# First chunk's gate sums formed in the last attention iteration, down weights partly loaded with a cast, row stores on ScalarE's queue

## What was changed

Three things are done. (1) The 16 gate sums of the first 512 tokens are formed in iteration 5, one for each block, in bank 7; ScalarE copies each to a float32 buffer, and it is stored to memory (glog) and loaded back for the first mixing chunk, where the sigmoid reads it from SBUF. The gate weights are copied as bf16 to memory ahead of that, in iteration 4. In the first chunk TensorE then has the GLU and the branch products only. The loads of three of the four kernel maps move to GpSimd's queue, those of the output weights and the first norm's weights to other places of the queue. (2) Of the down weights, blocks 14 to 21 are still copied in iteration 4; blocks 0 to 13 are loaded straight from the float32 weights with a cast, in seven transfers on GpSimd's queue after the last mixing addition. (3) The rows of h are stored from ScalarE's queue, behind ScalarE's cast of the row, and x rows 14 and 15 are loaded from that queue.

```diff
@@ -56,7 +56,7 @@
     x_d = din("x", [S_LEN, D])
     w_qkv_d = din("w_qkv", [6, 128, NKT, 768])
     w_u_d = din("w_u", [128, NKT, 512])
-    w_gate_d = din("w_gate", [8, 128, NKT, 2, 128])
+    w_gate_d = din("w_gate", [8, 128, 2, NKT, 128])
     ident_d = din("ident", [128, 128])
     cos_d = din("cosT", [128, S_LEN])
     sin_d = din("sinT", [128, S_LEN])
...
@@ -78,10 +78,11 @@
     mscr = nc.dram_tensor("mscr", [4, 128, 5, 2048], BF16, kind="Internal").ap()
     escr = nc.dram_tensor("escr", [4, 128, 3, 512], F32, kind="Internal").ap()
 
-    gtb = nc.dram_tensor("gtb", [8, 128, NKT, 2, 128], BF16, kind="Internal").ap()
+    gtb = nc.dram_tensor("gtb", [8, 128, 2, NKT, 128], BF16, kind="Internal").ap()
+    glog = nc.dram_tensor("glog", [8, 128, 2, 512], F32, kind="Internal").ap()
     ffb = nc.dram_tensor("ffb", [11, 128, NKT, 2, 256], BF16, kind="Internal").ap()
     brb = nc.dram_tensor("brb", [128, 20, 1024], BF16, kind="Internal").ap()
-    fdb = nc.dram_tensor("fdb", [128, 22, D], BF16, kind="Internal").ap()
+    fdb = nc.dram_tensor("fdb", [128, 8, D], BF16, kind="Internal").ap()
     kscr = nc.dram_tensor("kscr", [32, 16, KROW], BF16, kind="Internal").ap()
 
 
...
@@ -176,8 +177,11 @@
     Wsb = at("Wsb", A0 + 38400, [128, 4, 1024], BF16)
     Wo = at("Wo", A0 + 40448, [128, 8, 1024], BF16)
     MX = [at("MX%d" % i, A0 + o, [128, 8, 512], BF16) for i, o in enumerate((18432, 22016))]
-    WG = [at("WG%d" % i, A0 + o, [128, NKT, 2, 128], BF16)
-          for i, o in enumerate((20480, 36352, 37376, 9216, 10240, 11264))]
+
+    WG, GL = ([at("%s%d" % (nm, i), A0 + o, shape, dt) for i, o in enumerate((20480, 36352, 37376, 9216, 10240, 11264))]
+              for nm, shape, dt in (("WG", [128, 2, NKT, 128], BF16), ("GL", [128, 2, 512], F32)))
+    GH = [at("GH%d" % i, A0 + o, [128, NKT, 128], BF16) for i, o in enumerate((7168, 7680, 3584))]
+    GS = [at("GS%d" % i, A0 + 18432 + 512 * i, [128, 512], F32) for i in range(2)]
     NWG = 6
     GT = [[at("GT%d%d" % (i, b), A0 + 35328 + 512 * i + 256 * b, [128, 512], BF16) for b in range(2)] for i in range(2)]
     TM = [[at("TM%d%d" % (i, b), A0 + (33792 + 1024 * i + 512 * b - 512 if i + b else 29184), [128, 512], F32)
...
@@ -394,6 +399,8 @@
                 e.wait_ge(d_es[i], 32)
         tc, pr = divmod(m, 2)
         csl = slice(tc * 512, (tc + 1) * 512)
+        if (hq, m) == (1, 6):
+            e.wait_ge(p_gate, 16)
         e.wait_ge(a_nexp, 8 * hq + m + 1)
         for i in range(2):
             e.tensor_tensor(out=attnT[64 * i:64 * i + 64, tc, 2 * hq + pr, :], in0=ACC[0:64, 2 * pr + i, csl],
...
@@ -618,6 +625,8 @@
     def x_rows(j):
         if j in (10, 11):
             return XK[j - 10], d_xk[j - 10], 16
+        if j >= 14:
+            return XJ[j - 14], d_xh[j - 14], 16
         return XJ[j % 2], d_xj[j % 2], 16 * (j // 2 + (1 if j < 10 else 0))
 
     def ln_stats(e, c):
...
@@ -780,6 +789,8 @@
                     values(e, it, bi - 1)
                 elif it:
                     values(e, it - 1, 15)
+                if it == 5:
+                    gate_unit(e, bi)
         values(e, 5, 15)
         for q in range(4):
             chunk_outputs(e, q)
...
@@ -955,6 +966,17 @@
         chunk_inputs(3)
 
 
+
+    def gate_unit(e, u):
+        e.wait_ge(d_gh[u % 3], 16 * (u // 3 + 1))
+        if u:
+            e.wait_ge(a_gst, u)
+        else:
+            e.wait_ge(a_vev, 48)
+        for kt in range(NKT):
+            ins = e.matmul(PS[7], lhsT=GH[u % 3][:, kt, :], rhs=xT[:, kt, 0:512], start=(kt == 0), stop=(kt == NKT - 1))
+        ins.then_inc(p_gate, 1)
+
     def chunk_states(e, h):
         q = h // 2
         if h % 2 == 0:
...
@@ -1006,6 +1028,8 @@
     def turn_outputs(e, q):
         e.wait_ge(a_gel, 4 * (q + 1))
         e.wait_ge(v_gen, V["yg", q - 1] if q else V["bm", 7])
+        if q == 0:
+            e.wait_ge(a_gst, 16)
         for hb in range(2):
             pst = PS[6 + hb].bitcast(BF16)
             for i in range(8):
...
@@ -1033,17 +1057,17 @@
                     ins.then_inc(p_glu, 1)
             for dt in range(8):
                 n = tc * 8 + dt
-                if n < 8:
-                    e.wait_ge(d_wgf[n % NWG], 16 * (n // NWG + 1))
-                else:
-                    e.wait_ge(d_wg[n % NWG], 16 * (n // NWG - (1 if n % NWG < 2 else 0)))
-                for br in range(2):
+                if tc:
+                    e.wait_ge(d_wg[n % NWG], 16 * ((n - 8) // NWG + 1))
+                for br in range(2 if tc else 0):
                     if tc >= 3 and dt == 0:
                         e.wait_ge(v_ht, 4 * (tc - 2))
-                    if 2 * n + br >= 2:
+                    if n == 8:
+                        e.wait_ge(v_acc, 96)
+                    else:
                         e.wait_ge(a_gate, 2 * n + br - 1)
                     for kt in range(NKT):
-                        ins = e.matmul(PS[4 + br], lhsT=WG[n % NWG][:, kt, br, :], rhs=xT[:, kt, csl],
+                        ins = e.matmul(PS[4 + br], lhsT=WG[n % NWG][:, br, kt, :], rhs=xT[:, kt, csl],
                                        start=(kt == 0), stop=(kt == NKT - 1))
                     ins.then_inc(p_gate, 1)
                 if dt < 2:
...
@@ -1138,7 +1162,7 @@
                         if jj == 0 and nh == 0 and f in (0, 20, 21):
                             e.wait_ge(v_at, 22 * qt + max(f + 1, 20))
                         if j == 0 and nh == 0 and f in (0, 14):
-                            e.wait_ge(d_wdn, 16 if f == 0 else 32)
+                            e.wait_ge(*((d_wda, 16 * 7) if f == 0 else (d_wdn, 16)))
                         ins = e.matmul(PS[4 + nh], lhsT=AT[:, f, jj * 128:(jj + 1) * 128],
                                        rhs=Wdn[:, f, nh * 512:(nh + 1) * 512], start=(f == 0), stop=(f == 21))
                     ins.then_inc(p_dn, 1)
...
@@ -1151,6 +1175,8 @@
                 exponential(e, it, bi)
                 vals = [u - 16 for u in units(bi) if u >= 16] if it < 5 else []
                 norms = NORM_LN.get((it, bi), ())
+                if it == 5 and bi:
+                    gate_out(e, bi - 1)
                 for m in norms:
                     norm_ln(e, it // 5, m)
                 for bp in vals[:1]:
@@ -1169,6 +1195,7 @@
                                  bias=math.pi / 2).then_inc(a_ec, 1)
                     e.wait_ge(a_ec, 3 * q + 3)
                     e.dma_start(out=escr[q], in_=ec[:]).then_inc(d_es[q % 2], 16)
+        gate_out(e, 15)
         for q in range(4):
             gelu(e, q)
         for m in range(6, 8):
...
@@ -1187,6 +1214,14 @@
                      in_=PSALL[:, 0:4, 0:nk * 128].rearrange("p h (k q) -> p h k q", k=nk),
                      func=AF.Exp, scale=0.125).then_inc(a_exp, 1)
 
+
+    def gate_out(e, u):
+        e.wait_ge(p_gate, u + 1)
+        if u == 0:
+            e.wait_ge(g_q, 48)
+        if u >= 2:
+            e.wait_ge(d_gst[u % 2], 16 * (u // 2))
+        e.activation(out=GS[u % 2][:], in_=PS[7], func=AF.Copy).then_inc(a_gst, 1)
 
     def norm_ln(e, hq, m):
         tc, pr = divmod(m, 2)
...
@@ -1288,6 +1323,9 @@
         for bank in range(4):
             g0 = 4 * (bank // 2) + bank % 2
             e.wait_ge(p_y, 4 * q + bank + 1)
+            if q == 0 and bank == 0:
+                for i in range(2):
+                    e.wait_ge(d_gst[i], 128)
             if q >= 2 and bank == 0:
                 e.wait_ge(p_yt, 2 * (q - 1))
             e.activation(out=Ytok[q % 2][:].rearrange("p t (g h) -> p g t h", g=8)[:, g0:g0 + 3:2, :, :],
@@ -1308,6 +1346,8 @@
         if c:
             e.wait_ge(p_ht, 4 * c + i - 3)
         e.activation(out=HB[i][:], in_=HT1[i][:], func=AF.Copy).then_inc(a_hb, 1)
+        j = 4 * c + i
+        e.dma_start(out=hscr[j * 128:(j + 1) * 128, :], in_=HT1[i][:]).then_inc(d_hs[i], 16)
 
     def act_mix(e):
         for tc in range(4):
...
@@ -1322,10 +1362,13 @@
             for dt in range(8):
                 n = tc * 8 + dt
                 for br in range(2):
-                    e.wait_ge(p_gate, 2 * n + br + 1)
+                    if tc:
+                        e.wait_ge(p_gate, 2 * n + br + 1)
+                    else:
+                        e.wait_ge(d_gl[n % NWG], 16 * (n // NWG + 1))
                     if n >= 2:
                         e.wait_ge(v_ms, n - 1)
-                    e.activation(out=GT[br][n % 2][:], in_=PS[4 + br], func=AF.Sigmoid,
+                    e.activation(out=GT[br][n % 2][:], in_=PS[4 + br] if tc else GL[n % NWG][:, br, :], func=AF.Sigmoid,
                                  bias=bgate[:, br * 8 + dt:br * 8 + dt + 1]).then_inc(a_gate, 1)
                 if tc >= 2:
                     c = tc - 2
...
@@ -1352,6 +1395,10 @@
                         ln_norm(e, c, s - 1)
                     if 5 <= s < 9:
                         ln_cast(e, c, s - 5)
+                if qt == 0 and f == 9:
+                    for j in range(14, 16):
```

(147 more changed lines are left out.)

## The computation

```python
proj = x @ w_in                      # q | k | v (3 groups x 8 heads x 64) | u (512) | gate logits (2 x 1024)
attn = merged dilated attention of three groups          # 2048 x 512
y_s  = s5_ssm(u, ...)                                    # 2048 x 512
glu  = gelu(y_s) @ w_glu
y_ssm = (glu[..., :512] * sigmoid(glu[..., 512:])) @ w_ssm_br
y_attn = attn @ w_attn_br
gates = sigmoid(gate_logits + b_gate)
mixed = gates[..., 0, :] * y_attn + gates[..., 1, :] * y_ssm
h = layer_norm(ALPHA * x + mixed @ w_out, ln1_g, ln1_b)
ff = (silu(h @ w_ff_gate) * (h @ w_ff_up)) @ w_ff_down   # inner width 2816
out = layer_norm(ALPHA * h + ff, ln2_g, ln2_b)
```

## Baseline

| | before |
|---|---|
| median of 3 runs | 1267.51 us (1267.24 to 1272.29) |
| profiled execution, its own time | 1264.71 us |
| span of the slowest core in it | 1262.8 us |
| TensorE (PE) busy | 1161.1 us, 92% |
| VectorE (DVE) busy | 695.0 us, 55% |
| ScalarE (ACT) busy | 389.1 us, 31% |
| GpSimd (POOL) busy | 318.5 us, 25% |
| chain that ended last | PE 80%, DVE 8%, issue 5%, DMA 3%, ACT 3% |

### One profiled run, no edit

How to read it: one execution, slowest core, us unless ns; L and a number is a source line. 1 busy time by engine, 2 the same in 40 slices (tenths; PEclk the granted TensorE clock), 3 DMA queues, 4 the chain that set the end, 5 groups by cost and what they waited for, 6 DMA issues and landing times.

```text
span 1262.8 us, 20699 instructions; the slowest of 8 cores (1254.3 to 1262.8 us)
## 1 busy us (share of the span) xinstructions
PE 1161.1 (92%) x7496; PEld 601.2 (48%) x7496; DVE 695.0 (55%) x980; ACT 389.1 (31%) x516; POOL 318.5 (25%) x337
## 2 busy tenths in 40 slices
PE   4799889898999954799999999999999999999997
PEld 3564364555575543444444444444444444444443
DVE  5797957687867579732254645472521352153125
ACT  4562343344432243532215153332021111101110
POOL 4203644355554332122215253330000000000000
PEclk9899999998999955899999999999999999999999
DMA  9936989996768962797225328675264136216102
GB/s 160 174 120 153 123 162 122 130 158 79 99 87 118 133 226 70 210 220 243 101 100 201 132 95 300 222 247 188 84 250 151 49 137 228 103 67 233 35 17 84
DMA packets 49442, 183.48 MB, mean 145 GB/s; under 512 B 5728, under 2 KB 20832, under 8 KB 39904
## 3 DMA queue, kind: packets, MB, share of 16 engines
q0 software_dynamic: 12544, 58.23, 28.7%
q1 hardware_dynamic: 36224, 120.78, 28.3%
q10 hardware_dynamic: 576, 3.15, 0.7%
HBM read 192.68 MB, written 57.66 MB: 198 GB/s over the span
## 4 chain that ended last, share of the span: by engine, by line
PE 80%; DVE 8%; issue 5%; DMA 3%; ACT 3%; POOL 0%; DVEq 0%; ACTq 0%; POOLq 0%; SPq 0%
PE ps L1121 24%; PE ps L1142 12%; PE ps L823 9%; PE ps L1046 9%; PE ps L874 7%; PE ps L1088 4%; PE ps L841 3%; PE ps L929 2%; PE ps L1056 2%; PE ps L1061 2%; DVE BM L415 2%; PE ps L860 2%; PE ps L1031 2%; DMA xin<-x 1%; DMA WB<-w_qkv 1%
## 5 line engine op out<-in xcount | busy, mean ns | idle before, releaser
L1121 PE MATMUL ps<-xT,WF 128*128 128x512 bf16 x1408 | 304.7, 379 | 0.0
L1121 PEld LDWEIGHTS ps<-xT,WF 128*128 128x128 bf16 x1408 | 137.7, 98 | 165.6
L823 PE MATMUL ps<-xT,WB 128*128 128x512 bf16 x768 | 180.7, 382 | 10.3 <-DVE RC L350 5.0
L744 DVE TENSOR_TENSOR AT<-ps,SG 128x512 bf16<-128x512 f32 x88 | 60.9, 692 | 209.1 <-PE ps L1121 204.2
L1142 PE MATMUL ps<-Wdn,AT 128*128 128x512 bf16 x704 | 152.6, 379 | 0.0
L1446 POOL TENSOR_SCALAR_AFFINE_SELECT PB<-PB 128x512 bf16<-128x512 bf16 x150 | 102.2, 701 | 122.1 <-ACT PB L1186 122.1
L1186 ACT ACTIVATE PB<-ps 128x1024 bf16<-128x1024 f32 (+1 forms) x96 | 80.2, 835 | 136.6 <-PE ps L841 135.3
L1346 ACT ACTIVATE SG<-ps 128x512 f32<-128x512 f32 x88 | 52.6, 598 | 225.5 <-PE ps L1121 221.9
L1046 PE MATMUL ps<-xT,WG 128*128 128x512 bf16 x512 | 115.7, 379 | 0.0
L823 PEld LDWEIGHTS ps<-xT,WB 128*128 128x128 bf16 x768 | 70.8, 98 | 91.5 <-issue 19.8
L1142 PEld LDWEIGHTS ps<-Wdn,AT 128*128 128x128 bf16 x704 | 68.8, 98 | 83.1 <-issue 0.2
(11 more groups left out here) (158 smaller groups left out, 1353.6 us busy)
## 6 DMA issues: line engine op xcount, KB each, us to landing
WF<-ffb SPq DMA_DIRECT2D x44, 1024.0 KB, 8.1
WG<-gtb SPq DMA_DIRECT2D x24, 512.0 KB, 3.5
ffb<-w_ff POOLq DMA_DIRECT2D x11, 1024.0 KB, 43.5
hscr<-HT POOLq DMA_DIRECT2D x16, 512.0 KB, 5.1
XJ<-hscr SPq DMA_DIRECT2D x16, 512.0 KB, 4.2
WB<-w_qkv POOLq DMA_DIRECT2D x5, 1536.0 KB, 14.8
out<-PRE SPq DMA_DIRECT2D x15, 512.0 KB, 2.7
XJ<-x POOLq DMA_DIRECT2D x14, 512.0 KB, 3.5
```

The source lines that it names most:

```text
L744: e.tensor_tensor(out=AT[:, f, :], in0=PS[1 + 2 * (f % 2)], in1=SG[:], op=ALU.mult).then_inc(v_at, 1)
L823: ins = e.matmul(PS[bank], lhsT=WB[it % 2][:, kt, off:off + 128], rhs=xT[:, kt, tc * 512:(tc + 1) * 512], start=(kt == 0), stop=(kt == NKT ...
L1121: ins = e.matmul(PS[2 * (f % 2) + which], lhsT=WF[kk % NWS][:, kt, which, (f % 2) * 128:(f % 2) * 128 + 128], rhs=xT[:, kt, qt * 512:(qt + ...
```

## Measured

The kernel now needs 1.1% less time.

The median of the changed kernel was 1255.21 us (1254.38 to 1255.79) beside 1269.22 us for the kernel before (four runs; the median of the first three was 1267.51); the ratio is 0.9889 with a 95% interval of 0.9861 to 0.9917. One run of four took 1429.43 us with one die's clock at 0.81 to 0.83; it is left out of the ratio. The same kernel, timed again beside the experiments, gave 1254.21 us and 0.9878 (0.9854 to 0.9902). So the change gives back about 14 us, where 22 us were forecast.

What follows compares the result with a forecast made beforehand. TensorE was taken to set the pace in the first mixing chunk, VectorE in iteration 5. The terms -25 + 2 + 1 - 1 + 1 = -22 us took 1267.5 to about 1245 us, range 1238 to 1256.

Steps and rivals of the forecast that it cites:

- The first mixing chunk gives back about 25 us: First mixing chunk: taking out gate matmuls, 8 x 3.45 = 27.6 us on TensorE, makes the chunk about 25 us shorter.
- The estimate of 1.9 to 2.1 us for a channel group: First mixing chunk: 1.73 us of branch products plus hand-overs between the other engines, instead of 5.18 us a group.
- Iteration 5 stays bound by VectorE and the clock comes up: Iteration 5: VectorE busy 18.6 of 20 us; 27.6 us more matmuls fit under it as TensorE's clock rises from 0.50.
- 2 us for longer turns: Iteration 5: longer turns of scores, values and copies, with 16 more copies on ScalarE of 0.6 us each, cost 2 us.
- 1 us lost to the last sum's trip to memory: Ahead of the first GELU: the last gate sum's store to memory costs about 1 us.
- 1 us won by the clock: State-space outputs: a clock already up when they begin gives about 1 us back.
- The down weights and row stores: 0 to 1 us: Down weights have some 80 us until first use and row stores wait for nothing; both put at 0 to 1 us.
- The way to the other side that the prediction named: Iteration 5 stays at half clock, TensorE bounds it, it grows about 23 us, time near 1272 us; slower 0.05.

## Looking back

### Why the prediction was right in direction and range, and too hopeful by a third

The prediction said 22 us, to 1245 us with a range of 1238 to 1256; measured were 14 us, 1255.21 us beside 1269.22. The time lies inside the range by 0.8 us, and that is luck as much as merit: nothing in the prediction's sum stood for the wait that took it there. The main cause of the outcome: the first mixing chunk became 26.7 us shorter because 128 matmuls left it, and some 8 us of that were given back ahead of iteration 5, where TensorE waits for its first gate weights, whose load takes 22 us beside a casting copy on GpSimd's queue. With only that copy issued later the kernel took 1241.85 us, ratio 0.9782 (0.9760 to 0.9803) against 0.9878 (0.9854 to 0.9902) for the changed kernel on the same chip. Stages below are means of the 8 cores' profiles.

- *The first mixing chunk gives back about 25 us.* Right, a little low: 51.3 to 24.6 us, 26.7. The estimate of 1.9 to 2.1 us for a channel group assumed that hand-overs between ScalarE, VectorE and GpSimd would show; the group took 1.73 us, its branch products alone, and TensorE waited for none of the three after the chunk's first branch products.
- *Iteration 5 stays bound by VectorE and the clock comes up; 2 us for longer turns.* Right on both, and a little low on the price: VectorE busy 18.6 of 20 us as before, TensorE 14, the granted clock 0.83 and 0.91 where it was 0.50 (the two levels are 1.2 and 2.4 GHz, and the windows mix them). The matmuls of a gate sum took 1.89 us together, 3.57 us where the clock was low, in the first sum right after the wait for instance. The Trainium skill's page "TensorE: Matmul & The Clock Gate", section "Part 1: The HAM clock gate (the "warmup" mystery)", has this gate at full or half rate and nothing between; the two durations agree. Iteration 5 grew by 3.0 us. Three waits of ScalarE for the stores of the sums (10.5 us on one core) looked like the reason and were not: with four bf16 buffers they were gone, and the iteration still took 67.1 us, the kernel 1251.88 us, ratio 0.9864 (0.9840 to 0.9888). The 3 us lie in VectorE's own busy time, 58.6 us before and 61.4 us after for the same instructions, and not in longer turns; why its instructions took longer was not isolated.
- *The state-space outputs: 1 us lost to the last sum's trip to memory, 1 us won by the clock, nothing in all.* Missed by a little: they grew by 1.7 us. On one core the first GELU waits 2.9 us for the last store, and TensorE 2.4 us for the GELU.
- *The down weights and row stores: 0 to 1 us.* Right for the place where they act: from the first feed-forward matmul to the end it is 481.8 us (481.5 before), and 481.6 with both parts undone. Wrong as a price of the part on the down weights. Its worth is in what it takes out of the copying in iteration 4: with the full copy of 22 blocks back behind the gate weights' copies (and the row stores back on GpSimd's queue) the kernel took 1285.36 us, ratio 1.0141 (1.0118 to 1.0164), slower than before, as the gap ahead of iteration 5 grew from 13 to 47 us. The shorter copy is thus worth about 30 us here, and without it the gate sums were a loss.
- *The step that failed: the sum had no term for how the gate weights get to iteration 5.* They are copied with a cast to memory, read back in pieces of 256 KB, and needed at the first block. The prediction priced matmuls and engines there and took the loads for granted. On the slowest core the changed kernel's first loads were issued at 435.5 us, when the weights' copy had landed, and 11 us before TensorE was free for them. That would do for a load of 3 to 8 us, as it is without the copy; it took 22 us, since 2 MB of down weights were still being copied and a load of 768 KB stood ahead in its own queue. TensorE waited 10.57 us on the slowest core; the gap between the last value projection and the first state product grew from 5.2 to 13.3 us. With the copy issued in the second chunk the load took 5.4 us and the gap 4.6 us.

With that term the account closes: -26.7 + 8.1 + 3.0 + 1.7 + 0.3 = -13.6 us, against -22 forecast and -14 measured. The gap is 8.1 of the 8.4 us between forecast and sum; the misses of the other terms all but cancel.

The way to the other side that the prediction named, a clock that stays low in iteration 5 and makes TensorE the bound, did not come. The true danger stood elsewhere: 14 more blocks in the copying queue were enough for a slower kernel.

How the copy holds the loads: while both the software queue (the one that casts) and the hardware queue had work, the DMA engines took packets from them one for one, and the copy's packets are far larger. In 16 us of the changed kernel each queue finished 89 packets, 1.46 MB (16 KB a packet) against 0.55 MB (6 KB). In 40 us of the kernel with the full copy it was 209 packets and 4.35 MB against 210 and 0.78 MB, the software queue with 87.1% of the engines' time and the hardware queue with 10.3%. The Trainium skill's page "DMA: Bandwidth & Descriptors", section "Queues, rings and completion order", says that each engine goes round the queues that have work, one whole packet at a time; the counts agree. So each small packet of a load costs the wait for one large packet of the copy. In the changed kernel, when the gate weights' load was issued, the copy's 2 MB (128 packets) were left, and about 120 packets of another load, the phases of the state-space scans (768 KB), stood ahead in its own queue: the phases landed at 455.9 us with the copy's last packet (455.9), and the gate weights at 457.3 us. In the kernel with the full copy the phases landed at 461.9 us, and the 128 packets of the gate weights took 22 us more beside copy packets of 22 KB, to 484.2 us (copy 484.0). A gate weight load with no phases ahead of it was not tried; as an estimate, 22 us x 16 KB / 22 KB = 16 us, it would still miss the 11 us that TensorE leaves it beside the shorter copy.

### What to carry to other kernels

When work is moved into an idle stretch of an engine, price its operands' road as well as its busy time: when their load is issued, what else the DMA engines are doing then, and what was queued just ahead, in its own queue and in another. A long casting copy on GpSimd's queue was no background traffic here; put it where nothing small is awaited, or keep it short: 2 MB in the second mixing chunk cost nothing that could be measured, 5.6 MB there cost 20 us. And a part of a change that pays nothing where it acts may be what makes another part pay, so take a change apart before calling a part idle.

### What the runs showed of the hardware that was not expected

- Two queues with work shared the DMA engines by packets and not by bytes: 89 against 89 in 16 us, 90 against 91 in another 16 us, with 16 KB against 6 KB and 22 KB against 2 KB in each packet.
- By that a 256 KB load on the hardware queue landed 3 to 8 us after its issue without the copy, 18 to 23 us after it with 2 MB of a casting copy left to do, and 51 to 56 us with 5.6 MB (first load, 8 cores each).
- ScalarE's waits for stores, 10.5 us in an iteration of 67 us, cost nothing that could be measured: without them the iteration took 67.1 us.
- VectorE needed 61.4 us where it had needed 58.6 us for the same instructions, once TensorE's and ScalarE's added work and the loads and stores of the sums ran beside it; which of them does it was not isolated.
